# Chunk inverse of a delta-rule mixer: 32x32 tiles on compact diagonal blocks for four levels, one 32x32 block per head for the last

**Trace summary.** How to read it: one execution, slowest core, us unless ns; L and a number is a source line. 1 busy time by engine, 2 the same in 40 slices (tenths; PEclk the granted TensorE clock), 3 DMA queues, 4 the chain that set the end, 5 groups by cost and what they waited for, 6 DMA issues and landing times. The chain is left out here.

```text
span 1095.3 us, 24864 instructions
## 1 busy us (share of the span) xinstructions
PE 1020.0 (93%) x10457; PEld 766.3 (70%) x10457; DVE 562.5 (51%) x1194; ACT 371.1 (34%) x796; POOL 442.2 (40%) x459
## 2 busy tenths in 40 slices
PE   5999999799999899999999999999997999997886
PEld 5777778588888887888888788885464555554442
DVE  6577777656555553777654546333365322221225
ACT  3444545545555443444325452000112111110113
POOL 7646646245455423878573334440001122221110
PEclk9999999999999999999999999999999999998998
DMA  8022221030000006641034224233969999999996
GB/s 262 11 75 75 82 83 39 2 85 4 4 5 4 4 4 161 196 115 39 16 95 148 77 77 154 77 115 134 418 258 380 385 415 414 414 417 416 411 378 234
DMA packets 86008, 182.99 MB, mean 167 GB/s; under 512 B 9897, under 2 KB 59589, under 8 KB 78218
## 3 DMA queue, kind: packets, MB, share of 16 engines
q1 hardware_dynamic: 79325, 168.59, 42.4%
q0 software_dynamic: 5088, 8.43, 2.1%
q10 hardware_dynamic: 1485, 4.39, 1.0%
HBM read 172.98 MB, written 17.55 MB: 174 GB/s over the span
## 5 line engine op out<-in xcount | busy, mean ns | idle before, releaser
L2324 POOL DMA_INDIRECT d_y<-tl_xn,ex_sidx x32 | 32.0, 1000 | 110.9 <-DVE tl_xn L2916 103.2
L2912 DVE SCALAR_TENSOR_TENSOR ex_sg<-tl_psA,ex_slot_rs,ex_sg 128x128 f32<-128x128 f32 x32 | 11.2, 351 | 123.1 <-ACT ex_sg L2683 122.9
L2319 POOL DMA_INDIRECT tl_xn<-d_tok,ex_gidx x16 | 16.8, 1050 | 141.5 <-DVEq L2907 78.2
L264 PE MATMUL psv<-xT,w_sum 128*128 128x260 f32 x256 | 61.5, 383 | 0.8 <-DVE uv_gu L1597 0.6
L226 POOL TENSOR_TENSOR w_sum<-w 128x512 f32<-128x512 f32 x16 | 21.1, 1322 | 94.1 <-PE mg_w L264 93.9
L264 PEld LDWEIGHTS psv<-xT,w_sum 128*128 128x128 f32 x256 | 48.5, 190 | 9.0 <-issue 1.0
L2683 ACT ACTIVATE ex_sg<-tl_psA,ex_slot_rs 128x128 f32<-128x128 f32 x32 | 11.7, 367 | 121.9 <-PE tl_psA L2517 121.9
L1060 PE MATMUL ck_b<-ck_X,ck_V 64*64 64x64 f32 x1280 | 50.1, 222 | 2.7 <-issue 1.6
L264 PE MATMUL rk_ps<-xT,rk_w 128*128 128x260 f32 x208 | 50.1, 384 | 0.0
L264 PE MATMUL rk_ps<-xS,rk_w 128*128 128x260 f32 x200 | 48.6, 386 | 0.0
L1060 PEld LDWEIGHTS ck_b<-ck_X,ck_V 64*64 64x64 f32 x1280 | 43.1, 134 | 4.3 <-issue 4.1
(11 more groups left out here) (645 smaller groups left out, 2802.8 us busy)
## 6 DMA issues: line engine op xcount, KB each, us to landing
wd<-in_moe_w_down SPq DMA_DIRECT2D x13, 1024.0 KB, 23.1
rk_w<-in_w_in SPq DMA_DIRECT2D x12, 1024.0 KB, 5.5
w_uv<-in_w_in SPq DMA_DIRECT2D x16, 512.0 KB, 5.3
w<-in_w_in SPq DMA_DIRECT2D x8, 1024.0 KB, 5.9
tl_x<-in_moe_w_down SPq DMA_DIRECT2D x8, 1024.0 KB, 19.1
xT<-in_moe_w_gate SPq DMA_DIRECT2D x5, 1024.0 KB
xT<-in_moe_w_up SPq DMA_DIRECT2D x5, 1024.0 KB
w<-in_proj_a SPq DMA_DIRECT2D x4, 1024.0 KB, 5.0
```

The lines of the kernel that those rows point to most:

```text
L264: ins = eng.matmul(bank[:, 0:TH], w[:, k, :], x[:, k, :], start=(first and k == 0), stop=(last and k == NK // 2 - 1), skip_group_check=True)
L2319: eng.indirect_dma_start(out=xg[:, p % 2, :], out_offset=None, in_=m.d_tok, in_offset=bass.IndirectOffsetOnAxis(ap=gidx[:, p:p + 1], axis= ...
L2324: eng.indirect_dma_start(out=m.d_y2, out_offset=bass.IndirectOffsetOnAxis(ap=rows, axis=0), in_=yo[:, x, :], in_offset=None, bounds_check= ...
L2912: eng.scalar_tensor_tensor(out=sg[:, out, :], in0=psg[out][:, P:2 * P], scalar=scale, in1=sg[:, out, :], op0=ALU.mult, op1=ALU.mult).then_ ...
```

**Starting point.**

- device time, median of 3 runs: 1097.21 us (1092.08 to 1097.7)
- profiled execution: span, first to last instruction: 1095.3 us
- mean granted TensorE clock: 0.984
- TensorE matmul (PE) busy: 1020.0 us, 93%, x10457
- weight loads (PEld) busy, beside PE: 766.3 us, 70%
- VectorE (DVE) / ScalarE (ACT) / GpSimd (POOL) busy: 562.5 / 371.1 / 442.2 us

**Computes.**

```python
def wkv7_scan(s0, r, w, k, v, a, b):
    def step(s, inp):
        r_t, w_t, k_t, v_t, a_t, b_t = inp
        sa = jnp.einsum('bhij,bhj->bhi', s, a_t)
        s = s * w_t[:, :, None, :] + sa[..., :, None] * b_t[..., None, :] + v_t[..., :, None] * k_t[..., None, :]
        y = jnp.einsum('bhij,bhj->bhi', s, r_t)
        return s, y
    ...
    s_last, ys = lax.scan(step, s0, xs)
    return jnp.moveaxis(ys, 0, 1), s_last
```

**Modification.**

- The first four levels work only on the two 32x32 diagonal blocks of each head. `Z`, and the masked product in `V`, are kept compact: 32 columns for each head, where the block that a row belongs to is given by its partition. Every matmul of these levels becomes two, on 32 rows and 32 columns each.
- `X` stays 64 wide, with zeros outside the diagonal blocks. Those columns of the PSUM bank are set to zero once, ahead of the first chunk, and the matmuls leave them alone.
- In the fourth level the new `Z` is made only for the first block of each head. The last level is one 32x32 block per head: one product matmul and one update matmul on 32 rows, no mask, and only the second 32 columns of `X` are copied back.
- The transpose of `X` at the start of a chunk is done in 32x32 blocks, and the masks are compact.

```diff
@@ -25,7 +25,8 @@
 NC = TP // CH
 G = 2
 GP = NP // G
-LEVELS = (2, 4, 8, 16, 32)
+LEVELS = (2, 4, 8, 16)
+BL = 32
 OFF_V = D
 OFF_SHIFT = 2 * D
 SHIFT = 3 * D + 256
@@ -166,8 +167,12 @@
     step.wait()
     for half in range(2):
         own = slice(HD * half, HD * (half + 1))
-        step.did(eng.tensor_copy(m.levels[own, :, :], wide[own, :, own]))
+        step.did(eng.tensor_copy(m.singles[own, :], wide[own, 0, own]))
         step.did(eng.tensor_copy(m.ident2[own, :], m.ident[own, own]))
+    step.wait()
+    for quarter in range(4):
+        own = slice(BL * quarter, BL * (quarter + 1))
+        step.did(eng.tensor_copy(m.levels[own, :, :], wide[own, 1:, own]))
     step.wait()
@@ -917,7 +922,7 @@
         mbs = [sb(f"ck_mb{n}", [P, NP, P]) for n in range(2)]
         nb = sb("ck_nb", [P, NP, CH])
         X = sb("ck_X", [P, NP, CH])
-        Z = sb("ck_Z", [P, NP, CH])
+        Z = sb("ck_Z", [P, NP, BL])
         V = sb("ck_V", [P, NP, CH])
         rh = sb("ck_rh", [P, NP, HD])
         st = sb("ck_st", [P, NP, HD])
@@ -933,12 +938,13 @@
         def pair_sems(name):
             return [sem(f"k_{name}{g}") for g in range(G)]
 
+        s_none = sem("k_none")
         s_eo, s_tk, s_tb, s_zt, s_w, s_x, s_z, s_rhs, s_ry, s_u, s_y, s_s = \
             (pair_sems(n) for n in ("eo", "tk", "tb", "zt", "w", "x", "z", "rhs", "ry", "u", "y", "s"))
         s_mb, s_lk, s_nb, s_bkt, s_v_e, s_x1, s_z1, s_w_e, s_x_e, s_z_e, s_rh_e, s_u_e, s_y_e, s_st, s_s0 = \
             (pair_sems(n) for n in ("mb", "lk", "nb", "bkt", "v_e", "x1", "z1", "w_e", "x_e", "z_e", "rh_e", "u_e",
                                     "y_e", "st", "s0"))
-        NL = len(LEVELS)
+        NL = len(LEVELS) + 1
         block = ctx.enter_context(nc.Block())
 
         def grp(g):
@@ -950,7 +956,17 @@
         def b64(ap, at=0):
             return ap[:, at:at + GP * HD].rearrange("p (n c) -> p n c", c=HD)
 
+        def b32(ap):
+            return ap[:, 0:GP * BL].rearrange("p (n c) -> p n c", c=BL)
+
+        def bx(g):
+            return b64(bank[g][3], GP * HD)
+
+        def rows_of(half, j):
+            return slice(half.start + BL * j, half.start + BL * (j + 1))
+
         lo, hi = slice(0, HD), slice(HD, P)
+        cols_of = [slice(BL * j, BL * (j + 1)) for j in range(2)]
 
         def heads(g):
@@ -1005,7 +1021,9 @@
                 eng.wait_ge(s_x1[g], c + 1)
                 eng.wait_ge(s_mb[g], c + 1)
                 for n, p, own, other in heads(g):
-                    last = eng.matmul(b64(bank[g][0])[own, n, :], X[own, p, :], m.ident[own, own], start=True, stop=True)
+                    for j, cols in enumerate(cols_of):
+                        rows = rows_of(own, j)
+                        last = eng.matmul(b32(bank[g][0])[rows, n, :], X[rows, p, cols], m.ident[rows, rows], start=True, stop=True)
                 last.then_inc(s_zt[g], 1)
 
             def turn_bk(c, g):
@@ -1038,8 +1056,13 @@
                     else:
                         eng.wait_ge(s_z_e[g], c * (NL - 1) + lv)
                     for n, p, own, other in heads(g):
-                        last = eng.matmul(b64(bank[g][1])[other if lv else own, n, :], nb[own, p, :], Z[own, p, :],
-                                          start=True, stop=True)
+                        if lv < NL - 1:
+                            for j, cols in enumerate(cols_of):
+                                last = eng.matmul(b32(bank[g][1])[rows_of(other if lv else own, j), n, :], nb[rows_of(own, j), p, cols],
+                                                  Z[rows_of(own, j), p, :], start=True, stop=True)
+                        else:
+                            last = eng.matmul(b32(bank[g][1])[rows_of(other, 1), n, :], nb[rows_of(own, 0), p, cols_of[1]],
+                                              Z[rows_of(own, 0), p, :], start=True, stop=True)
                     last.then_inc(s_w[g], 1)
                 for g in range(G):
                     if lv == 2:
@@ -1050,17 +1073,29 @@
                     if lv == 0:
                         eng.wait_ge(s_bkt[g], c + 1)
                         eng.wait_ge(s_v_e[g], c * 2 + 2)
+                        eng.wait_ge(s_none, G)
                     else:
                         eng.wait_ge(s_x_e[g], c * NL + lv)
                     eng.wait_ge(s_w_e[g], c * NL + lv + 1)
-                    for n, p, own, other in heads(g):
-                        at = other if lv else own
-                        if lv < NL - 1:
-                            new_z = eng.matmul(b64(bank[g][2])[own, n, :], X[at, p, :], V[at, p, :], start=True, stop=True)
-                        new_x = eng.matmul(b64(bank[g][3])[other, n, :], V[at, p, :], X[at, p, :], start=True, stop=True)
                     if lv < NL - 1:
-                        new_z.then_inc(s_z[g], 1)
-                    new_x.then_inc(s_x[g], 1)
+                        update(g, other_half=lv > 0, both=lv < NL - 2)
+                    else:
+                        for n, p, own, other in heads(g):
+                            last = eng.matmul(bx(g)[rows_of(other, 0), n, cols_of[1]], V[rows_of(other, 1), p, 0:BL],
+                                              X[rows_of(other, 1), p, cols_of[1]], start=True, stop=True)
+                        last.then_inc(s_x[g], 1)
+
+            def update(g, other_half, both):
+
+                for n, p, own, other in heads(g):
+                    for j, cols in enumerate(cols_of):
+                        at = rows_of(other if other_half else own, j)
+                        if both or j == 0:
+                            new_z = eng.matmul(b32(bank[g][2])[rows_of(own, j), n, :], X[at, p, cols], V[at, p, 0:BL],
+                                               start=True, stop=True)
+                        new_x = eng.matmul(bx(g)[rows_of(other, j), n, cols], V[at, p, 0:BL], X[at, p, cols], start=True, stop=True)
+                new_z.then_inc(s_z[g], 1)
+                new_x.then_inc(s_x[g], 1)
 
             def old_rhs(c, g):
                 eng.wait_ge(s_s0[g], c * 2 + 2)
@@ -1168,7 +1203,7 @@
             for c in range(NC):
                 for g in range(G):
                     eng.wait_ge(s_zt[g], c + 1)
-                    eng.activation(Z[:, grp(g), :], b64(bank[g][0]), ACT.Copy).then_inc(s_z1[g], 1)
+                    eng.activation(Z[:, grp(g), :], b32(bank[g][0]), ACT.Copy).then_inc(s_z1[g], 1)
                 for g in range(G):
                     if c:
                         eng.wait_ge(s_st[g], c)
@@ -1184,14 +1219,15 @@
                     if lv < NL - 1:
                         for g in range(G):
                             eng.wait_ge(s_z[g], c * (NL - 1) + lv + 1)
-                            eng.activation(Z[:, grp(g), :], b64(bank[g][2]), ACT.Copy).then_inc(s_z_e[g], 1)
+                            eng.activation(Z[:, grp(g), :], b32(bank[g][2]), ACT.Copy).then_inc(s_z_e[g], 1)
                     if lv == 2:
                         for g in range(G):
                             eng.wait_ge(s_rhs[g], c + 1)
                             eng.activation(rh[:, grp(g), :], b64(bank[g][0]), ACT.Copy).then_inc(s_rh_e[g], 1)
                     for g in range(G):
                         eng.wait_ge(s_x[g], c * NL + lv + 1)
-                        eng.activation(X[:, grp(g), :], b64(bank[g][3]), ACT.Copy).then_inc(s_x_e[g], 1)
+                        kept = slice(0, CH) if lv < NL - 1 else cols_of[1]
+                        eng.activation(X[:, grp(g), kept], bx(g)[:, :, kept], ACT.Copy).then_inc(s_x_e[g], 1)
                     if lv == 0 and c + 1 < NC:
                         exponentials(c + 1)
                     if lv == 3:
@@ -1248,12 +1284,19 @@
                 eng.tensor_copy(wv[lo, grp(0), 1, :], b64(bank[0][3])[lo]).then_inc(s_v_e[0], 1)
                 for lv in range(NL):
                     if lv == 0 and c == 0:
-                        eng.wait_ge(s_sv, 1)
+                        eng.wait_ge(s_tb[1], 1)
+                        eng.wait_ge(s_v_e[1], 2)
+                        eng.wait_ge(s_v_e[0], 2)
+                        for g in range(G):
+                            eng.memset(bx(g), 0.0).then_inc(s_none, 1)
                     for g in range(G):
                         eng.wait_ge(s_w[g], c * NL + lv + 1)
-                        eng.tensor_tensor(V[:, grp(g), :], b64(bank[g][1]),
-                                          m.levels[:, lv + 1, :].unsqueeze(1).to_broadcast([P, GP, CH]), ALU.mult)\
-                           .then_inc(s_w_e[g], 1)
+                        if lv < NL - 1:
+                            eng.tensor_tensor(V[:, grp(g), 0:BL], b32(bank[g][1]),
+                                              m.levels[:, lv, :].unsqueeze(1).to_broadcast([P, GP, BL]), ALU.mult)\
+                               .then_inc(s_w_e[g], 1)
+                        else:
+                            eng.tensor_copy(V[:, grp(g), 0:BL], b32(bank[g][1])).then_inc(s_w_e[g], 1)
```

(5 more changed lines are left out.)

**Forecast.** The prediction took the chunk stage's eight chunks, chains in series between TensorE, VectorE and ScalarE, as the bound. Level gains less tile-shape costs summed to some 2.1 us a chunk, 17 us over eight: 1080 us, range 1067 to 1104.

**Effect.** Slower: a run takes 7.9% more time than it did.

The changed kernel takes 1183.31 us (median; 1178.01 to 1187.85) against 1097.38 us before: ratio 1.0788, 95% interval 1.0756 to 1.0819. It is 86 us slower. The profiled execution has a span of 1181.4 us.

The account below looks back on a forecast made before the run.

Parts of the forecast that it names:

- the sequencer can issue faster than 15 ns: Chunk-stage matmuls on TensorE: four started within 20 ns of a wait's end, so doubled instructions could issue below 15 ns each.
- The strongest way to the other side: Updates of levels 1 to 4 bound by issue at 20 ns per matmul with load; kernel near 1135 us, slower chance 0.15.
- The update 0.1 us shorter: Both groups' update matmuls in levels 1 to 4: 128 half-width instructions over twice the tiles, 0.1 us saved.
- The product 0.2 us shorter: One group's product matmuls in levels 1 to 4: 0.68 us in 64x64 tiles, 0.2 us less in 32x32 blocks.
- The copies: Half the free size takes an estimated 0.13 us from the 0.42 us masking copy, 0.09 from the 0.38 us Z copy.
- The sum: Gains of all levels and the turn of X, less tile-shape changes: some 2.1 us a chunk, 17 us over eight.
- the rival's price: At 20 ns per matmul with its load, updates of levels 1 to 4 lengthen by 1.6 us each; products gain nothing.
- the 0.45 us that the prediction gave to each: Third and fourth levels: old-state products hide the masking copy, leaving 0.45 us of about 0.5 us gain in each.
- A gain here arrives whole at the end: Chunk stage, 228 to 415 us: nothing changes behind it and weight loads wait for freed buffers, so its whole gain reaches the end.
- The last level and the turn of X give 0.6: Fifth level as one 32x32 block per head plus the transposition of X: 0.6 us gained together per chunk.
- changes of tile shape: Extra switches of tile shape in a chunk: a cost of perhaps 0.2 us, taken off the gains.

**Why the prediction was wrong.**

**The main cause.** The change gave TensorE more instructions than were brought in to it in time. Its program comes in packets of 256 instructions. The chunk stage needs 72 of them in place of 48, and the waits that end 1.2 to 1.6 us behind such a packet grew from 8.0 to 73.2 us: 65 of the 86 us that the kernel lost. With the same 32x32 tiles but only half of their matmuls in levels 1 to 4 (the second block of each head left out, so that the inverse is incomplete; 48 packets) the stage took 207.6 us in place of 282.1, and these waits were 7.3 us. The Trainium skill, "Advanced Engine Details and Errata", section ISA Cache, has the instruction cache in lines of 16 KB, 256 instructions. By that, the trace agrees: the packets are 16,384 bytes, and from one long wait to the next TensorE ran a multiple of 256 instructions.

**The step that failed: "the sequencer can issue faster than 15 ns".** The prediction took that from four matmuls that started within 20 ns at the end of a wait, and with it put the doubled number of matmuls at no cost; waits for the instructions themselves, 73.2 us in the end, were no term of its sum. That was the pace out of instructions already there, and it was right for a burst: 8.7 to 10.6 ns in the updates. Over more than 256 instructions the pace is that of the packets. They never came closer than 3.26 us apart in the changed kernel, 3.80 us in the median. Half of 256 instructions are matmuls, so that is 25 ns for each at best and 30 in the median. A chunk of 1128 matmuls, with their loads and 22 semaphore instructions 2278 in all, is 8.9 packets: 29 us at 3.26 and 34 at 3.80. A chunk took 34.3 us. Before it was 1508 instructions, 5.9 packets, 19 to 22 us, in a chunk that took 23.6. The kernel before stood just below this pace, and its own profile page had the packets, 48 of these 83 in the stage:

```profile
q8 instruction: 83, 1.36, 0.5%
```

What sets the 3.26 to 3.80 us is not shown: one packet took 0.88 to 1.45 us.

**The strongest way to the other side** that the prediction named, a stream bound by issue at 20 ns for a matmul with its load, ending near 1135 us with a chance of 0.15, came nearest, but not by its own mechanism. In the updates TensorE started a matmul every 8.7 ns while it had instructions; the limit was how fast they were brought in. And the price was too small: not 20 ns on the updates alone but 25 to 30 on the matmuls of the whole stage.

**"The update 0.1 us shorter".** Wrong even without the waits: both groups' updates of a level were 64 x 15.1 = 0.97 us and became 128 x 8.7 = 1.11 us at the full clock, 1.36 us at half. Twice the tiles did not double the pace: the updates, on eight 32x32 tiles, followed each other at 8.7 ns, and the products, on four, at 8.9. Smaller matmuls do go faster on their tile, but not by their moving columns: when only these were halved in 64x64 tiles, the products kept 29.7 ns against 30.0. With 32 columns and rows of weights too they fell to 16.6, also on two tiles. For each tile that is 60 and 33 ns. The Trainium skill, "TensorE: Matmul & The Clock Gate", section LDWEIGHTS, says that a weight load's time goes by its columns, at 1.2 a nanosecond; an estimate from it is 53 ns for 64 columns and 27 for 32. The 60 and 33 ns measured are near that; no run here halved the columns of the weights without their rows.

**"The product 0.2 us shorter".** Right at the full clock, 0.45 us in place of 0.68. At half the clock it was 0.68 again.

**The copies.** Sized right: the masking copy took 0.29 us in place of 0.42 on VectorE, the Z copy 0.28 in place of 0.38 on ScalarE.

**The sum.** Its terms, 0.2, 0.5, twice 0.45 and 0.6 less 0.2, give 2.0 us a chunk and not 2.1, so 16 us and not 17; nothing hangs on it. In the rival's price, 1.6 us for each level's updates holds for three levels. The fourth has 96 update instructions and not 128, which is 1.0 us at 20 ns.

**What the levels give.** With the second 32x32 block of each head left out of levels 1 to 4, hence without the waits, the masking copy of level 2 came 1.74 us behind that of level 1 in place of 2.45, a gain of 0.7 (means of six chunks), with half of the matmuls gone too. Behind it, where ScalarE makes the exponentials, the next came after 2.59 us in place of 2.67: the prediction had 0.2 for that. From there on, where the clock was low, the intervals grew, from 3.55 to 4.27 and from 3.67 to 3.94 us, and the 0.45 us that the prediction gave to each did not come.

**What the prediction did not have: the clock.** It fell from 0.99 to 0.67 over the stage, between full (2.4 GHz) and half (1.2 GHz), and came back up in each chunk around the matmuls of the new state: 224 of their 256 started at the full clock, but only 152 of the 512 of the scores. The 32 old-state products of the third level took 1.66 us there (274.29 to 275.95 us), against 0.94 at the full clock before (303.41 to 304.35):

```profile
L1105 PE MATMUL psv<-ck_wv,ck_L x64: 314/314/370, 241.4 to 481.7; 128*64 128x64 f32 x64
```

```profile
L1070 PE MATMUL psv<-ck_wv,ck_L x64: 222/222/270, 233.4 to 400.8; 128*64 128x64 f32 x64
```

(duration of one, least, median and most, in ns; changed kernel, then before.) The low clock went with the small tiles and not with the waits: it was 0.69 with half the small matmuls and hardly a wait, and 0.93 with 28 us of waits in 64x64 tiles. Its share in the loss is not settled. All 256 old-state matmuls of the third level and 233 of the 256 of the fourth ran at half the clock. At 0.72 us more for each 32 that is an estimated 11 us over the chunks, if TensorE had nothing else to wait for. The rest beside the waits is 21 us, with the longer updates in it; with half the matmuls and the low clock the stage was 11.6 us over before. Large matmuls added to raise the clock brought it only to 0.72, and to 0.83 with half the small matmuls.

**"A gain here arrives whole at the end".** It held for the loss. The stretch behind the stage took 681.5 us in both kernels.

**"The last level and the turn of X give 0.6".** The last level alone as one 32x32 block a head, put into the kernel before, gave a ratio of 0.998 (0.996 to 1.0), and its stage was 197.1 against 196.0 us. Its matmuls followed each other at 16.6 ns in place of 30.0, and the waits for instructions grew from 8.0 to 12.3 us. The turn of X was not run alone, and no run prices the 0.2 us that the prediction took off for changes of tile shape.

**What to carry to other kernels.**

Where TensorE runs small matmuls, count its instructions before its columns: divide the matmuls and weight loads of a stage by 256 and compare the stage with so many packets at 3.3 to 3.8 us, as these traces have them. If that is near the stage's time, expect a change that splits matmuls to be held up by its instructions however good it is for the array, and one that only shortens them to gain little, as the last level did here. A burst behind a wait says what TensorE can start, not what it can be fed.

**What the runs showed of the hardware.**

- TensorE's instructions came in packets of 16 KB. In the changed kernel's stage a packet took 0.88 to 1.45 us, and TensorE, if it had run dry, went on 1.2 to 1.6 us after it had landed. Packets were at least 3.26 us apart there, and never under 3.24 in the stage of any run.
- In float32, on one 64x64 tile, a matmul with its weight load took 60 ns, with 64 moving columns as with 32; on one 32x32 tile with 32 columns 33 ns (two tiles in use, 30.0 and 16.6 ns from start to start). At the full clock the median pace was 8.9 ns over four 32x32 tiles and 8.7 over eight.
- The clock fell to half in stretches of 32x32 matmuls, though TensorE was busy for 190.7 of 207.6 us in the run with half of them (mean clock 0.69). One level of five in 32x32 blocks left it at 0.98.
